# Narrower waits, three weight tiles kept apart, and a written-out start of the last seven-product stage in a one-core float32 block

## The diff under test

It does six things. (1) `older(s, n)` takes n off the count, and many waits of an engine on its own last instruction become waits on the one before it, or go, where the last one wrote nothing that is read or overwritten. (2) In a norm's parts ScalarE makes `hn` of the next chunk ahead of the high part of the last. (3) The weight splits of the first three units of `b_w_qz` get places of their own in `opB` (`APART`), all made by GpSimd, and the first is made ahead of the last unit of the stage before; units two and three take other PSUM banks. (4) After `U_QZ` the sum of a modulation goes on TensorE's queue behind a unit's second half and not between the halves; the first head's loads go on ScalarE's queue. (5) In the sliding-window attention the sum and the reciprocal of the softmax's row totals are made during the next step's scores, and ScalarE rounds a value tile inside the exponentials. (6) In the last seven-product stage (`U_FFN`) the work of ScalarE and VectorE for the first two pairs is written out in an order of its own, and GpSimd's sums for the second pair wait for two token parts.

```diff
-AFTER_PAIR = {U_QZ + 2: "b"}
+APART = (U_QZ, U_QZ + 1, U_QZ + 2)
+SPLIT_ORDER = {U_QZ - 1: U_QZ, U_QZ: U_QZ - 1}
...
-UPPER = {u + i for u in QUADS for i in range(2, 6)} | set(OPENING)
+UPPER = {u + i for u in QUADS for i in range(2, 6)} | set(OPENING) | set(APART[1:])
...
+        def apart(u, part):
+
+            return opB[:, 0, 2 * (u - APART[0]) + part, :].rearrange("p (k n) -> p k n", n=P)
...
+            if u in APART:
+                return apart(u, part)[:, k, :]
...
-        head_in = [sem(f"head_in{s}") for s in range(2)]
-        value_in = [sem(f"value_in{s}") for s in range(2)]
+        head_in = [sem(f"head_in{s}") for s in range(3)]
+        value_in = [sem(f"value_in{s}") for s in range(3)]
...
+        def older(s, n):
+
+            return now(s) - n
...
+                    if b == 1 and y is not None:
+                        swa_high(y)
...
                 if t < SWA_STEPS:
-                    exps(t)
+                    exps(t, y)
                 elif not values_first(t):
                     rows_exp(t)
-                y = valued_at(t - 1)
-                if y is not None and y < SWA_STEPS and y % 4 >= 2:
+                if t >= SWA_STEPS and y is not None:
                     swa_high(y)
...
+                    if x and b == 1:
+                        swa_total(x - 1)
+                    if x and b == 2:
+                        swa_reciprocal(x - 1)
...
+            def swa_total(x):
+                c = x % 4 * 4
+                r = small[:, RI + c:RI + c + 4]
+                dve.wait_ge(act_done, at("sec_e", x, 0))
+                dve.wait_ge(dve_done, older(dve_done, 1))
+                dve.tensor_tensor(r, r, small[:, RS + c:RS + c + 4], ALU.add).then_inc(dve_done, 1)
+                step(dve_done, "swa_total", x)
+
+            def swa_reciprocal(x):
+                c = x % 4 * 4
+                r = small[:, RI + c:RI + c + 4]
+                dve.wait_ge(dve_done, at("swa_total", x))
+                dve.reciprocal(r, r).then_inc(dve_done, 1)
+                step(dve_done, "swa_r", x)
...
+                if x == SWA_STEPS - 1:
+                    swa_total(x)
+                    swa_reciprocal(x)
+                dve.wait_ge(dve_done, at("swa_r", x))
...
-                    for h in range(HEADS):
-                        head_loads(h)
+                    for h in range(1, HEADS):
+                        head_loads(sp, h)
...
-                if u not in AFTER_PAIR:
-                    pool.wait_ge(w_in[u % 2], at("w_in", u))
-                    if u - 2 in OPENING:
-                        pool.wait_ge(pe_done, at("unit", u - 4, 1))
-                    elif u >= 2 and u not in OPENING and u - 2 not in NO_UNIT and u - 2 not in AHEAD:
-                        pool.wait_ge(pe_done, at("unit", u - 2, 1))
-                    pool.wait_ge(pool_done, now(pool_done))
-                    pool.tensor_copy(hi, raw).then_inc(pool_done, 1)
-                    step(pool_done)
-                if u in AFTER_PAIR:
-                    pool.wait_ge(act_done, at("tile_hi", u))
+                if u in APART:
+                    raw, hi, lo = blocks(u)
+                pool.wait_ge(w_in[u % 2], at("w_in", u))
+                if u == U_QZ + 3:
+                    pool.wait_ge(dve_done, at("lo", "b", 13))
+                if u == U_QZ + 4:
+                    pool.wait_ge(pe_done, at("unit", u - 6, 1))
+                elif u - 2 in OPENING or u - 2 in APART:
+                    pool.wait_ge(pe_done, at("unit", u - 4, 1))
+                elif u in APART:
+                    pool.wait_ge(pe_done, at("unit", U_KV + 1, 1))
+                elif u >= 2 and u not in OPENING and u - 2 not in NO_UNIT and u - 2 not in AHEAD:
+                    pool.wait_ge(pe_done, at("unit", u - 2, 1))
+                pool.wait_ge(pool_done, now(pool_done))
+                pool.tensor_copy(hi, raw).then_inc(pool_done, 1)
+                step(pool_done)
                 pool.wait_ge(pool_done, now(pool_done))
                 pool.tensor_tensor(lo, raw, hi.bitcast(F32), ALU.subtract).then_inc(pool_done, 1)
                 step(pool_done, "split", u)
...
+                    if (q, i) == (U_FFN, 1) and which in (P5, P7):
+                        pool.wait_ge(dve_done, at("token_lo", q, P5 if which == P5 else P4, QK - 1))
...
-                    pool.wait_ge(pool_done, now(pool_done))
+                    pool.wait_ge(pool_done, older(pool_done, 1) if which in (P7, P3) else now(pool_done))
...
-                    split(u)
+                    split(SPLIT_ORDER[u] if u in SPLIT_ORDER else u)
...
-                    former = u - (4 if u - 2 in OPENING else 2)
+                    former = u - (4 if u - 2 in OPENING or u - 2 in APART[1:] else 2)
                     pe.wait_ge(reader(former), at("free", former))
+                if u == APART[2]:
+                    pe.wait_ge(act_done, at("v_hi", U_QZ - 1))
...
-                    product(PS[:, bank(u, hf), :], w_hi[:, s], w_lo[:, s], rhs, UNITS[u][3], 0, ("unit", u, hf), ready, hf, norms)
+                    hi_w, lo_w = (apart(u, 0), apart(u, 1)) if u in APART else (w_hi[:, s], w_lo[:, s])
+                    product(PS[:, bank(u, hf), :], hi_w, lo_w, rhs, UNITS[u][3], 0, ("unit", u, hf), ready, hf, norms)
...
-                    if u in MOD_SUM_IN and hf == halves[-1 if u < U_AOUT else 0]:
+                    if u in MOD_SUM_IN and hf == halves[-1 if u < U_AOUT or u > U_QZ else 0]:
...
-                if u >= 2:
-                    pe.wait_ge(reader(u - 2), at("free", u - 2))
-                if u >= 2:
-                    pe.wait_ge(reader(u - 1), at("free", u - 1))
+                pe.wait_ge(reader(u - 2), at("free", u - 2))
                 for hf in range(2):
                     for k in range(KC):
                         pe.wait_ge(dve_done, at("h_" + ready, k, hf))
                         for s in (u % 2, 1 - u % 2):
-                            for n, (w, part) in enumerate(((w_hi, 0), (w_lo, 0), (w_hi, 1))):
-                                ins = pe.matmul(PS[:, 2 * s + hf, :], w[:, s, k, :],
+                            for n, (w, part) in enumerate(((0, 0), (1, 0), (0, 1))):
+                                ins = pe.matmul(PS[:, bank(u + (s != u % 2), hf), :], weight(u + (s != u % 2), w, k),
                                                 op_in[:, part, k, hf * HALF:(hf + 1) * HALF],
...
+            def act_hn(n, x, shift):
                 hf, j = divmod(x, KC)
                 s = x % 2
                 act.wait_ge(dve_done, at("gains", "a_norm_g") if n == "a" and x < 2 else at("xn", n, x))
-                act.wait_ge(act_done, now(act_done))
+                act.wait_ge(act_done, older(act_done, 1))
                 act.activation(hn_of(n, x), xn[:, s, :], ACT.Identity, bias=mod[:, shift, j:j + 1],
...
-                act.wait_ge(act_done, now(act_done))
+
+            def act_hi(n, x):
+                hf, j = divmod(x, KC)
+                if n == "b" and j == 0:
+                    act.wait_ge(pe_done, at("unit", U_QZ - 1, hf))
+                act.wait_ge(act_done, at("hn", n, x))
                 act.activation(opA[:, 0, j, hf * HALF:(hf + 1) * HALF], hn_of(n, x), ACT.Copy).then_inc(act_done, 1)
                 step(act_done, "hi", n, x)
+
+            def act_part(n, x, shift, last):
+
+                if (n, x) != ("b", 0):
+                    act_hn(n, x, shift)
+                if x and x - 1 >= last:
+                    act_hi(n, x - 1)
...
-                        act_part(n, x, shift)
-                for u in (v for v, m in AFTER_PAIR.items() if m == n):
-                    act.wait_ge(w_in[u % 2], at("w_in", u))
-                    act.wait_ge(pe_done, at("unit", u - 2, 1))
-                    act.wait_ge(act_done, now(act_done))
-                    act.activation(w_hi[:, u % 2], w_raw[:, u % 2], ACT.Copy).then_inc(act_done, 1)
-                    step(act_done, "tile_hi", u)
-
+                        act_part(n, x, shift, 0)
+
+                act_hi(n, 2 * KC - 1)
...
+                if n:
+                    square("a", (n - 1) % KC, (n - 1) // KC)
+            square("a", KC - 1, 1)
...
+                if n == KC - 2:
+                    act_hn("b", 0, B_SHIFT)
...
+                if n == KC - 3:
+                    head_loads(act, 0)
...
             first_copies(*CLASSIC[1])
-            snap(q, 0, 1)
             for hf in range(2):
                 z_high(0, hf)
+            snap(q, 0, 1)
             weight_high(q, 1, P1)
             weight_high(q, 1, P2)
+            weight_high(q, 1, P6)
+            weight_high(q, 1, P5)
+            snap(q, 0, 2)
             for hf in range(2):
                 first_tap(1, hf)
+            weight_high(q, 1, P7)
+            weight_high(q, 1, P4)
             z_store(0)
-            snap(q, 0, 2)
-            weight_high(q, 1, P6)
-            weight_high(q, 1, P5)
             for hf in range(2):
                 gelu(1, hf)
```

(136 more changed lines are left out.)

33 lines of the change are left out of this document (13 added, 20 removed).

## What the kernel has to compute

```python
# first block
proj = modulated_norm(x, norm_g, shift, scale) @ w_in            # "a": 1024 -> 4096
y = b_gate * causal_dwconv(c_gate * u, conv_w) * silu(z)
x = x + gate * (y @ w_out)
k, v = modulated_norm(x, ...) @ w_kv                              # "kv"
q, z = modulated_norm(x, ...) @ w_qz                              # "b"
o = stick_breaking_attention(q, k, v) * silu(z)                   # 16 heads of 64
x = rmsnorm(x + gate * (o @ w_out), final_norm_g)
# second block
h = rmsnorm(x, norm1_g) * (1 + scale1) + shift1
qa, ka, va, qd, kd, vd, ga, gd = split(h @ w_in)                  # "n1"
out_a = sliding_window_attention(qa, ka, va, sinks)               # 8 heads, window 128, softmax with a sink
out_d = diff_attention(qd, kd, vd)                                # 4 heads, causal
x = x + gate1 * ((sigmoid(ga) * (out_a @ w_a) + sigmoid(gd) * (out_d @ w_d)) @ w_out)
h2 = rmsnorm(x, norm2_g) * (1 + scale2) + shift2                  # "n2"
a, g = split(h2 @ w_up)                                           # 2 x 2816
x = x + gate2 * ((gelu(conv(a)) * g) @ w_down)
x = rmsnorm(x, final_g)
```

## Where the time went without the edit

| | |
|---|---|
| time before, median of 3 runs | 2678.81 us (2678.25 to 2681.57) |
| profiled execution, its own time | 2679.75 us |
| its span | 2677.9 us |
| mean granted TensorE clock | 0.986 |
| TensorE (PE) busy | 2578.6 us, 96% |
| VectorE (DVE) busy | 1508.8 us, 56% |
| ScalarE (ACT) busy | 1075.3 us, 40% |
| GpSimd (POOL) busy | 882.8 us, 33% |
| DMA | 374.78 MB, mean 140 GB/s |

### Its profile

One profiled execution on the slowest core, in us unless ns is written; L12 is line 12 of the kernel. 1 busy time (PEld: TensorE's weight loads), 2 busy tenths in 40 slices (PEclk: granted clock), 3 DMA queues, 4 the chain that ended last, 5 costly groups with the idle time before them and its releaser, 6 DMA issues.

```text
span 2677.9 us, 34202 instructions
## 1 busy us (share of the span) xinstructions
PE 2578.6 (96%) x12391; PEld 2152.3 (80%) x12391; DVE 1508.8 (56%) x2083; ACT 1075.3 (40%) x1865; POOL 882.8 (33%) x627
## 2 busy tenths in 40 slices
PE   5999999999899999999999997899998999999998
PEld 4888887888787799988788887778876888888887
DVE  5675665640423466657863436876578777771212
ACT  5200002521400488865643436771265545440000
POOL 2233331022233466640432220243102333335664
PEclk8999999999999999999999999999999999999999
DMA  6344444353256544444353338415242333339833
GB/s 248 92 147 128 150 130 134 95 186 113 102 207 187 144 107 105 109 134 126 126 189 127 118 104 204 163 58 173 79 142 95 111 111 110 111 117 322 282 94 120
DMA packets 377268, 374.78 MB, mean 140 GB/s; under 512 B 36323, under 2 KB 284556, under 8 KB 376972
## 3 DMA queue, kind: packets, MB, share of 16 engines
q1 hardware_dynamic: 346844, 303.91, 38.1%
q10 hardware_dynamic: 30256, 68.69, 6.9%
HBM read 286.55 MB, written 85.98 MB: 139 GB/s over the span
## 4 chain that ended last, share of the span: by engine, by line
PE 80%; DVE 9%; ACT 4%; DMA 4%; issue 2%; SPq 1%; POOL 1%; ACTq 0%; DVEq 0%; POOLq 0%
PE PS L1793 30%; PE PS L1878 23%; PE PS L1947 8%; PE PS L811 5%; PE PS L789 2%; PE PS L2018 2%; DMA mod_raw<-in_w_ada 2%; PE PS L1837 1%; PE PS L775 1%; PE PS L774 1%; PE PS L1860 1%; DVE opBf L3017 1%; ACT opBf L2161 1%; PE PS L934 1%; PE PS L1992 1%
## 5 line engine op out<-in xcount | busy, mean ns | idle before, releaser
L1793 PE MATMUL PS<-opA,w_hi 128*128 128x512 f32 x2176 | 679.1, 392 | 3.0 <-POOL w_lo L1596 3.0
L1793 PEld LDWEIGHTS PS<-opA,w_hi 128*128 128x128 f32 x2176 | 410.0, 188 | 89.1 <-POOL w_lo L1596 3.4
L1793 PE MATMUL PS<-opA,w_lo 128*128 128x512 f32 x1088 | 424.5, 390 | 0.0
L1591 POOL CAST w_hi<-w_raw 128x1024 fp32r<-128x1024 f32 (+1 forms) x117 | 124.5, 1064 | 782.3 <-PE PS L1793 463.2
L1878 PE MATMUL PS<-opB,Xr 128*128 128x512 f32 x1120 | 307.9, 392 | 10.5 <-ACT M L2340 10.5
L1596 POOL TENSOR_TENSOR w_lo<-w_raw,w_hi 128x1024 fp32r<-128x1024 f32 (+1 forms) x118 | 285.5, 2420 | 35.6 <-ACT w_hi L2220 26.2
L1878 PE MATMUL PS<-opA,Xr 128*128 128x512 f32 x980 | 274.0, 390 | 1.3 <-DVE M L3041 1.2
L2673 DVE SCALAR_TENSOR_TENSOR M<-mod_raw,small,M 128x512 f32<-128x512 f32 x168 | 177.4, 1056 | 144.2 <-DMA mod_raw<-in_w_ada 82.9
L1878 PEld LDWEIGHTS PS<-opB,Xr 128*128 128x128 f32 x1120 | 211.7, 189 | 56.1 <-ACT M L2340 11.7
L1793 PEld LDWEIGHTS PS<-opA,w_lo 128*128 128x128 f32 x1088 | 205.2, 189 | 42.3 <-issue 0.2
L1878 PEld LDWEIGHTS PS<-opA,Xr 128*128 128x128 f32 x980 | 183.5, 188 | 40.5 <-DVE M L3041 2.1
(11 more groups left out here) (266 smaller groups left out, 4755.2 us busy)
## 6 DMA issues: line engine op xcount, KB each, us to landing
mod_raw<-in_w_ada SPq DMA_DIRECT2D x96, 256.0 KB, 2.9
z_dram<-opB ACTq DMA_DIRECT2D x44, 512.0 KB, 3.9
w_raw<-in_a_w_in SPq DMA_DIRECT2D x32, 512.0 KB, 4.6
hin<-q_dram SPq DMA_DIRECT2D x64, 256.0 KB, 5.9
w_raw<-in_w_down SPq DMA_DIRECT2D x32, 512.0 KB, 4.0
opA<-z_dram SPq DMA_DIRECT2D x60, 256.0 KB, 5.1
mod_raw<-in_b_mod_w SPq DMA_DIRECT2D x48, 256.0 KB, 2.8
X<-x_dram SPq DMA_DIRECT2D x24, 512.0 KB, 6.8
```

The lines of the kernel that those rows point to most:

```text
L1591: pool.tensor_copy(hi, raw).then_inc(pool_done, 1)
L1793: ins = pe.matmul(ps, w[:, k0 + k, :], rhs(part, k0 + k), start=(k == 0 and n == 0), stop=(k == chunks - 1 and n == 2))
```

## Forecast, written ahead of the run

TensorE was taken as the bound, busy 2578.6 of 2677.9 us. Gains of 8.6 + 2.9 + 9.0 + 2.5 + 1.0 = 24.0 us were to bring 2678.8 to 2655 us, range 2645 to 2667.

## Timing with the edit

Run time went up by 0.72%.

The changed kernel takes 2698.98 us (median of 4 runs, 2697.59 to 2700.32) against 2679.24 us of the kernel before beside it: a ratio of 1.0072, interval 1.006 to 1.0085. It is slower by about 20 us, where 24 us less had been forecast.

The account below looks back on a forecast made before the run.

Parts of the forecast that it names:

- all else: Everything not priced elsewhere, the opening norm and the first head's loads: 1.0 us gained.
- The strongest way to the other side: Full VectorE starves TensorE 15 us in up-projection pairs two, three; b stage waits by norm chunk; about 2685 us; slower 0.03.
- Start of the b stage: Split-weight waits of 4.3 and 3.0 us go, 1.5 us left for the norm, clock gives 2.8: 8.6 us gained.
- Modulation sum: The modulation sum moves behind the unit's second half, so TensorE's wait goes: 2.9 us gained.
- Up-projection: Of TensorE's 8.6 us wait for the second pair's first product copy, 7.0 gained; clock gives 2.0: 9.0 us in all.
- Attention: Sliding-window attention: the 5.6 us wait for normalised rows shrinks by about 2.5; the rest of 15 us idle is DMA, stays.

## Review

### Why the prediction was wrong

The forecast was 2655 us, 24 us less than before; the changed kernel took 2699.0 us, 20 us more. The main cause of the 20 us is the new order of a norm's parts on ScalarE: the next chunk's `hn` ahead of the last chunk's high part. It makes a loop with VectorE that delivers a chunk of tokens every 2.70 us in the place of 1.57. Undone alone, it takes the changed kernel from 2699.0 to 2649.6 us; added alone to the kernel before, it takes that from 2680.7 to 2732.6 us. It costs 49 to 52 us, and the rest of the change gains 31.

- **Left out: the order of the norm parts.** The forecast left 1.5 us for the norm at the b stage and put the opening norm among "all else", worth a gain of 1.0; what the new order does to the pace of a norm had no term. This is the step that failed. The durations were in the trace of the kernel before: `hn` 0.82, high part 0.63, low part 0.69, `xn` 0.69, 2.83 us in all, and a chunk every 1.57 us. In both orders the four wait for each other in a ring. In the old order a round of the ring serves two chunks, 1.42 us each, which is less than the 1.57 us that ScalarE's two took with their waits for each other; in the new order a round serves one chunk, and 2.70 us were measured. Against the kernel with the order undone (1.43 us a chunk), the sixteen chunks of norm b take 20 us more, and the stretch with norm b and its pair took 17.0 us more (133.3 against 116.4): TensorE was idle there for 15.4 us against 3.2, and busy for 117.9 against 113.1 us at a slightly lower clock (0.99 against 1.00). The other stretches were longer by 9.7 us at norm a, 13.8 at norm n1 (TensorE idle 9.4 us against none, busy 4.5 us more), 4.3 at n2, 5.0 in the up-projection behind it and 1.4 in the attention of the second block. The kv norm has the same gaps on ScalarE, 1.36 us a chunk, but TensorE waited for none of its tokens and the stretch lost 0.1 us; why it is spared was not tested.
- **The strongest way to the other side** was named as a late VectorE at the up-projection and "the b stage's earlier start waits for its norm chunk by chunk", with 2685 us, and slower had a chance of 0.03. The second half of that sentence is what happened, but it was priced too low and seen at one norm of five, and as a matter of when the stage starts and not of how fast it feeds.
- **Start of the b stage, 8.6 forecast,** from two waits for split weights that would go (4.3 and 3.0 us), 1.5 us of new waiting and 2.8 us from a clock that would rise. Both waits went, and the granted clock of the stage's start rose from 0.92 to 1.00. With the order undone the stretch gained 6.3 us: TensorE waited 1.5 us for tokens, as estimated, but also 1.7 us ahead of the third unit, for which the profile names no releaser. The mechanism held; the size was a little high.
- **Modulation sum, 2.9 forecast,** from putting the sum behind a unit's second half. The wait of 2.9 us, at the first of three sums, did go, but 4.6 us came at the third, where there had been none (4.4 with the order undone). VectorE's steps for a sum start only when TensorE has done the sum before, and then wait for one DMA load after another. So the later sum starts the next chain later too: before, the chain to the third sum ran from 859.3 to 890.5 us, 31 us, and TensorE came to the sum after its end; in the changed kernel it ran from 875.3 to 912.5, 37 us, and TensorE waited. Between 880 and 925 us the DMA queues are 0.76 busy, and TensorE's granted clock is 0.84. Why the loads took longer was not tested. The stretch was 446.6 us before and 445.9 after, so the whole stretch gained 0.7 us.
- **Up-projection, 9.0 forecast,** from a copy of the second pair's first product that ScalarE makes sooner (7.0) and a clock that rises (2.0). The wait of 8.6 us for that copy went, and so did one of 1.9 us in the first pair. In the changed kernel 2.4 us for a sum of VectorE's in the first pair and 2.9 us for the copy of the third pair's first product (the stage's seventh copy, at three a pair) came in their place. With the norm order undone the waits are 4.8 us against 10.8 and the stretch gained 6.7 us, so the mechanism held and the size was too high: part of the waiting moved on by one pair. In the changed kernel TensorE waited 5.3 us, but its busy time rose from 376.2 to 380.0 us at a clock of 0.91 over the first 75 us, and the stretch gained 1.7.
- **Attention, 2.5 forecast,** for the wait for normalised rows, with the rest of 15 us idle in the sliding-window attention put down to DMA. The stretch gained 6.5 us (7.9 with the order undone), more than forecast. The wait for normalised rows fell from 5.6 to 3.2 us, but only to 4.8 with the order undone. The value products' waits for VectorE and ScalarE, 3.8 us before, 3.3 of them in those 15 us of idle time, fell to 0.4; they were no DMA waits, and the forecast had not counted them.
- **All else, 1.0 forecast.** With the order undone, the output of a with kv gained 3.1 and the n1 stretch 4.0 us, and n2 2.1. In the n1 stretch all waits of TensorE, 3.3 us before, are gone. That narrower self-waits did this is likely, but no run has them alone.

Everything but the norm order comes to a gain of 31 us against the 24 forecast. That these lie near each other is in part luck: two terms were too high and the modulation sum gave almost nothing, while attention and "all else" gave three times their terms and more. The forecast's sign was lost by the one omission.

The Trainium skill says in Perfetto Trace Analysis, Optimization Strategy, that the same gap repeating for a stretch on the engine that should be saturated can mean that there is no room for the next tile. This case agrees in part. TensorE's gap of 1.04 us repeats at nearly every chunk of the b pair, behind ScalarE's gap of 1.36 us:

```profile
722.53 1.66 PE L1899 MATMUL PS<-opA,opB 128*128 128x512 f32 x6 [1.04 <-DVE opA L2823]
```

But at n1, where every chunk has its own `hn`, ScalarE's gap was as long, and there it was the order of two queues. Room counted only once VectorE made `xn` ahead of the low part: then a chunk took 2.14 us at norm b with two `hn` buffers and 1.35 us at n1 with one for each chunk. The Trainium skill, Perfetto Trace Analysis, Optimizing Scalar/DVE Operations, speaks of Scalar and Vector work that is not saturated and still makes bubbles on other engines; the window of 45 us with TensorE at 31.66, VectorE at 19.74 and ScalarE at 23.46 is such a stretch.

### What to carry to other kernels

Before one engine's parts are put one ahead, write down the whole loop over both engines, with what each queue has in front of the next part, add it up, and divide by the number of chunks that one round serves: here 2.83 us for two chunks became 2.70 us for one, though no wait was added. Moving ScalarE one ahead needed VectorE one further ahead as well (2668.1 us in the place of 2699.0), and more buffers: with two a chunk still took 2.14 us, with one for each 1.35; three were not tried. Keeping the old order was best of all here, 2649.6 us. A change of many parts should be priced part by part at every place where each acts; here one line that looked neutral took back 31 us of gains and 20 more.

### What was not expected of the hardware

A wait of an engine for its own last instruction delays the next one, and the price can be read from start to start. On ScalarE the instruction behind `hn` (0.82 us long) starts 0.85 us after it where it waits for it, and 0.72 us after it in the changed kernel, where it does not; behind a high part (0.63 us long) it is 0.73 us with such a wait (kernel before), and 0.53 to 0.62 us without (the order of the norm parts undone). VectorE in the kernel before, with the wait:

```profile
708.38 0.69 DVE L2755 TENSOR_TENSOR opA<-hn,opA 128x512 fp32r<-128x512 f32 x1
709.11 0.69 DVE L2746 TENSOR_TENSOR xn<-X,M 128x512 f32<-128x512 f32 x1
```

Without it, in the changed kernel, `xn` starts 0.61 us after the low part. Each such wait cost 0.1 to 0.2 us at these sizes. Without it the next instruction starts about 0.1 us before the last one ends. A chunk of a norm came down only from 1.57 to 1.43 us by this, since there the ring over both engines (2.85 us for two chunks) sets the pace.
